# Expert stage of a hybrid trunk: TensorE's weighted sums follow VectorE's dots at a larger distance from the 10th to the 150th v row

## The edit

Three things. The table of lags gets two early points in place of one: the lag climbs from 28 to 52 over the first 24 v rows (before: to 50 over 50 rows), is 58 at row 72, and falls to 45 at row 200 as before. The reciprocal of the gate's total on VectorE is made 13 slots after the choice of its head instead of 7. And for v rows below 72 GpSimd asks for four more u rows ahead of each v row.

```diff
-LAGS = ((0, 28), (50, 50), (200, 45), (300, 30), (320, 30), (371, 13), (384, 13))
+LAGS = ((0, 28), (24, 52), (72, 58), (200, 45), (300, 30), (320, 30), (371, 13), (384, 13))
...
 def gate_slot(t, h):
-    return 4 if (t, h) < (0, 2) else choice_slot(t, h) + 7
+    return 4 if (t, h) < (0, 2) else choice_slot(t, h) + 13
...
             for n in range(HEADS * PK):
-                while asked < min(HEADS * PK, slot_at(max(0, n - RV)) + min(n, RV) + 1):
+
+                ahead = 5 if n < 72 else 1
+                while asked < min(HEADS * PK, slot_at(max(0, n - RV)) + min(n, RV) + ahead):
                     if asked == 4:
                         take(pool, ("qq", 0, 3))
                     gather_u(asked)
```

## The computation

```python
q = jnp.einsum('nd,dk->nk', xb, wq).reshape(P_TOK_BLOCK, P_HEADS, 2, P_DKEY // 2)
s = jnp.einsum('nhcd,hckd->nhck', q, subkeys)
sv, si = lax.top_k(s, P_TOPK)
...                                     # 16 experts of 16384 for each of 8 heads
g = jax.nn.softmax(fv, axis=-1)
ue = u[eidx]                            # rows of 1024 floats
ve = v[eidx]
act = jax.nn.gelu(jnp.einsum('nd,nhkd->nhk', xb, ue), approximate=False)
return jnp.einsum('nhk,nhkd->nd', (g * act), ve)
```

## The kernel as it stood

| | before |
|---|---|
| median of 3 runs | 1197.85 us (1196.71 to 1198.52) |
| profiled execution | 1200.51 us, span in the trace 1197.7 us |
| TensorE busy | 1052.0 us, 88% |
| VectorE busy | 794.2 us, 66% |
| GpSimd busy | 735.5 us, 61% |
| ScalarE busy | 363.4 us, 30% |
| DMA moved | 468.12 MB, mean 391 GB/s |
| of it indirect gathers | 402.70 MB |

### One profiled run, no edit

The page is one execution under the profiler, slowest core; times in us unless marked ns, Lnnn a source line. Parts: engine busy times, 40 slices in busy tenths (PEclk is TensorE's granted clock), DMA queues, the critical chain, the costliest instruction groups (busy, mean ns, idle before and its releaser), DMA issues.

```text
span 1197.7 us, 11355 instructions
## 1 busy us (share of the span) xinstructions
PE 1052.0 (88%) x3311; PEld 514.8 (43%) x3311; DVE 794.2 (66%) x1943; ACT 363.4 (30%) x853; POOL 735.5 (61%) x774
## 2 busy tenths in 40 slices
PE   9999999998958988987979899997788788778886
PEld 5768465665424533433535346442223222223332
DVE  2638986998666677997546574784664664774344
ACT  2535235325232343332312323321213212222120
POOL 0003555567646677777646566776776777776774
PEclk9999999999989999999989999999999999999999
DMA  9956999899999999999999999999999999999997
GB/s 373 410 211 235 404 409 396 320 389 409 406 401 409 400 410 408 410 408 409 406 412 408 409 409 366 404 409 414 409 410 410 409 410 409 409 409 395 409 409 291
DMA packets 125628, 468.12 MB, mean 391 GB/s; under 512 B 14072, under 2 KB 17152, under 8 KB 123392
## 3 DMA queue, kind: packets, MB, share of 16 engines
q0 software_dynamic: 110592, 402.70, 85.1%
q1 hardware_dynamic: 14976, 64.70, 13.6%
HBM read 462.86 MB, written 4.42 MB: 390 GB/s over the span
## 4 chain that ended last, share of the span: by engine, by line
PE 37%; DMA 29%; POOL 14%; DVE 12%; issue 7%; ACT 1%; POOLq 0%; DVEq 0%; SPq 0%; ACTq 0%
DMA UV<-in_p_v,EIDX 16%; PE PSUM L1976 15%; DMA UV<-in_p_u,EIDX 12%; POOL UV L579 7%; POOL UV L564 6%; PE PSUM L1556 6%; DVE UV L1473 5%; PE PSUM L1565 3%; PE PSUM L1755 3%; PE PSUM L1729 2%; PE PSUM L1570 1%; PE PSUM L1577 1%; PE PSUM L1772 1%; DVE SEL L213 1%; DVE SEL L219 1%
## 5 line engine op out<-in xcount | busy, mean ns | idle before, releaser
L1976 PE MATMUL PSUM<-UV,DIAG 128*128 128x512 f32 x1500 | 726.7, 616 | 127.0 <-DMA UV<-in_p_v,EIDX 121.3
L1473 DVE CUSTOM_DVE_ANT_0 UV<-UV,PSUM 128x1024 f32<-128x1024 f32 x384 | 464.6, 1218 | 303.1 <-DMA UV<-in_p_u,EIDX 299.3
L564 POOL DMA_INDIRECT UV<-in_p_u,EIDX x384 | 366.4, 954 | 239.6 <-issue 98.4
L1976 PEld LDWEIGHTS PSUM<-UV,DIAG 128*128 128x128 f32 x1500 | 265.6, 191 | 526.8 <-DMA UV<-in_p_v,EIDX 301.8
L579 POOL DMA_INDIRECT UV<-in_p_v,EIDX x376 | 360.0, 957 | 206.2 <-PE PSUM L1976 130.5
L999 ACT ACTIVATE DIAG<-CST,WGT 128x128 f32<-128x128 f32 x375 | 149.3, 401 | 687.0 <-PE PSUM L1976 686.3
L1556 PE MATMUL PSUM<-WR,XW 128*128 128x512 f32 (+1 forms) x128 | 50.6, 554 | 0.1
L1565 PE MATMUL PSUM<-XW,WR 128*128 128x256 f32 x192 | 42.3, 379 | 0.0
L1565 PEld LDWEIGHTS PSUM<-XW,WR 128*128 128x128 f32 x192 | 36.5, 190 | 6.8 <-issue 1.9
L1556 PEld LDWEIGHTS PSUM<-WR,XW 128*128 128x128 f32 x128 | 24.2, 190 | 25.3 <-issue 22.7
L1473 DVE DVE_READ_ACCUMULATOR2_ANT DOTS<- 128x1 f32 x384 | 31.6, 82 | 0.0
(11 more groups left out here) (292 smaller groups left out, 828.1 us busy)
## 6 DMA issues: line engine op xcount, KB each, us to landing
WR<-in_w_o SPq DMA_DIRECT2D x13, 512.0 KB, 9.0
UV<-in_p_u,EIDX POOLq DMA_INDIRECT x384, 10.9
UV<-in_p_v,EIDX POOLq DMA_INDIRECT x384, 10.9
WR<-in_p_wq SPq DMA_DIRECT2D x10, 512.0 KB, 7.3
UV<-in_w_o SPq DMA_DIRECT2D x2, 2048.0 KB, 14.3
UV<-in_p_wq SPq DMA_DIRECT2D x2, 2048.0 KB, 9.7
WR<-in_w_B SPq DMA_DIRECT2D x2, 2048.0 KB, 8.6
UV<-in_w_B SPq DMA_DIRECT2D x4, 512.0 KB, 6.7
```

What stands on the lines that cost most here:

```text
L564: nc.gpsimd.indirect_dma_start(UBUF[n % RU], None, a["p_u"], bass.IndirectOffsetOnAxis(EIDX[:, n:n + 1], 0)).then_inc(u_got[n % RU], 16)
L1473: v.tensor_tensor_reduce(out=row, in0=row, in1=XNP, scale=1.0, scalar=0.0, op0=ALU.mult, op1=ALU.add, accum_out=DOTS[:, i % 2, s:s + 1]).t ...
L1976: ins = mm(bank[6 + k][:, :], DIAG[:, m % ND, :], VBUF[m % RV][:, k * 512:(k + 1) * 512], start=False, stop=m % SLOTS == SLOTS - 1 or m == ...
```

## Measured

Change in run time: +0.59%.

The changed kernel takes 1204.34 us (median of 8 runs, 1201.74 to 1207.19); the kernel before took 1196.77 us beside it (median of 8, 1195.45 to 1198.52). The ratio is 1.0059, interval 1.0045 to 1.0074: slower by 7.6 us, where 1194.0 us was forecast.

A forecast was written before the change was run, and what follows sets the result against it. TensorE was taken to bound the kernel from about 100 to 280 us, transfers everywhere else. 15.5 us less TensorE work minus 11.5 us deferred transfer gave 4 us: 1197.9 - 4 = 1193.9, said as 1194.0 us, range 1188.5 to 1200.0.

The forecast's parts named there:

- The 4 us that the larger lag was to gain before 300 us: Early windows: 15.5 us less TensorE work minus 11.5 us of deferred DMA transfer gains 4 us, if VectorE follows.
- the four extra u rows were priced at nothing: The u rows asked for earlier were said to keep the DMA queue filled; the sum has no term for them.
- 9 sums less before slot 76 take 15.5 us off the binding engine: TensorE, busy without a gap from about 100 to 280 us: about 9 sums fewer at 1.72 us, 15.5 us.
- 9 v rows take 11.5 us off the DMA: Before slot 76: 9 v rows at 1.28 us leave the DMA's queue, 11.5 us, and come back later where TensorE has room.
- The step that VectorE follows, but will be the next limit: The 4 us gain needs VectorE to follow; it has slack from 150 to 300 us but is 95% busy in 220 to 240.
- 11.9 us of waits for u rows and 5.5 us for a gate: VectorE's slack from 150 to 300 us; the later gate slot takes the 5.5 us away, some slack can't be reached.
- The u rows asked for earlier keep the queue filled while TensorE is in a piece of projection.: Early u row requests fill the DMA's queue during TensorE's projection pieces of 6.91 us; no separate gain given.
- The way to the other side: Strongest way to a slower result: VectorE stays full, the DMA empties, deferred transfer is lost; 1202.5 us, chance of slower 0.17.
- Its first two steps: VectorE, full where the DMA starves, doesn't speed up; fewer v rows per dot empty the DMA, extra u rows hold v rows back.
- half of the deferred 11.5 us lost at the end: Last step of the slower case: half of the put-off 11.5 us of v row transfer is lost at the end, 1202.5 us.

## Review

### Why the prediction was wrong

**What failed.** Two steps. The 4 us that the larger lag was to gain before 300 us didn't come: 10.6 us of transfer are lost there against 8.8, since VectorE took over as the limit. And the four extra u rows were priced at nothing: with them 6.5 us of transfer are lost at 380 to 460 us, against 0.8 us before.

**What the loss is.** The change is slower because its two larger parts don't go together. The new lags alone took 1197.8 us and the four extra u rows alone 1194.6 us, beside 1196.8 us of the kernel before; both together, with the later gates, took 1204.3 us. The main cause is that u rows are still four further ahead than before, or are just being given back, when the engines are full at 380 to 460 us: without the extra rows the new lags (with the later gates) lose 0.8 us of transfer there and take 1197.1 us, with them they lose 6.5 us and take 1204.3 us. Given back at the 40th v row instead of the 72nd, with nothing else changed, the kernel took 1198.2 us: 6.1 of the 7.6 us are back. This late cost is nearly the same with the old lags (5.7 us of transfer with the extra rows alone, 5.9 with the later gates too). There an early gain of 5.3 us pays for it; with the new lags that gain is missing.

**The step that 9 sums less before slot 76 take 15.5 us off the binding engine, 9 v rows take 11.5 us off the DMA, and the difference of 4 us is gained.** The 11.5 us were about right, the 15.5 us weren't reached. From the start of dot 35 to that of dot 76, by VectorE's timeline and the v gathers that GpSimd issued meanwhile:

```
                     us      v gathers
before              113.7    30
new lags alone      106.3    22
changed kernel      105.0    21
extra u rows alone  110.5    29
```

The changed kernel passes this stretch 8.7 us faster and asks for nine v rows fewer in it, 9 x 1.28 = 11.5 us of transfer. Counted from the start of the launch and with the u rows, it begins dot 76 at 283.6 us against 294.2, 10.6 us earlier, with 113 gathers asked for against 122, again 11.5 us. By either count the gain doesn't exceed the debt. With the extra u rows alone dot 76 begins at 287.7 us, 6.5 us earlier, with the same 122 gathers: a gain without a debt. TensorE was indeed relieved: it is busy 32.6 of 40 us in 260 to 300 us, against 36.5 of before. VectorE took over as the bound: from dot 50 to dot 64 it needs 36.1 us in the changed kernel and 36.9 us before, 2.6 us a dot whichever the lags, and it is busy 39.0 of the 40 us from 260 on. A larger lag puts fewer v rows beside each dot (7 and not 10 in those 14 dots), and while the dots set the pace that leaves the DMA emptier: 380 GB/s in 260 to 300 us, where the kernel before has 409.

**The step that VectorE follows, but will be the next limit.** The gain of 4 us was given on the condition that VectorE follows, and there the sum failed. The condition was named, and priced as if it took nothing of the 4 us. VectorE was 96% busy in 220 to 240 us before; of the slack it was credited with, 11.9 us of waits for u rows and 5.5 us for a gate, nothing lay there. The gate's wait did go, and a wait of 7.1 us for the GELU of a head took its place. ScalarE makes it in order, and in 180 to 300 us it waits 71.7 us for sums of TensorE; that these held the GELU up is argued.

**"The u rows asked for earlier keep the queue filled while TensorE is in a piece of projection."** True with the old lags: the extra rows alone cut the transfer lost in 180 to 300 us from 8.8 to 3.5 us. Not true with the new ones, where 10.6 us are lost with the extra rows and 9.7 without: VectorE is 91% busy there with either, against 84% before, and has little use for earlier rows.

**What wasn't looked at.** The prediction named what the extra rows do where they are asked for and never what they do where they are given back. Between two v rows GpSimd asks for about one u row; to give back four it must ask for four v rows nearly on end, each after another of TensorE's sums, or leave the u ring full when VectorE next waits. Both happened at 380 to 460 us: in the changed kernel VectorE waited 12.4 us for ScalarE after dot 121 and GpSimd stood 9.5 us with it; when the rows were given back at the 60th v row, GpSimd stood 1.6 + 3.1 + 1.4 us at TensorE's sums instead and the kernel took 1202.9 us.

**The way to the other side** was told so: VectorE doesn't speed up, fewer v rows per dot leave the DMA emptier and the four rows hold v rows back, and half of the deferred transfer is lost at the end, 1202.5 us. It had a chance of 0.17 and lay outside the range that ended at 1200.0. Its first two steps are near what happened. Its third, half of the deferred 11.5 us lost at the end, isn't: from 1000 to 1190 us the changed kernel's DMA is no emptier than before (406 against 402 GB/s). Nor does its sum come out: half of 11.5 us on 1197.9 is 1203.6, not 1202.5. That the time lay near 1204.3 is luck.

**What stays open.** The two traces hold 3.6 of the 7.6 us. There is one trace of each kernel, so how often the DMA loses 3.5 us at 700 to 760 us, as in the trace of before, or some 5 us at 600 to 660 us, isn't known. The latter goes with the new lags: it is in three of their six traces and in none of the four with the old ones. The five executions of the changed kernel with a mean granted clock of 0.983 or more took 1201.7 to 1203.7 us, the other five 1203.9 to 1207.2 us, so some 2 of the 7.6 us (an estimate from these two groups) may belong to it. The wait at dot 121 couldn't be taken away cleanly: with VectorE's work moved five slots later, TensorE waited for it instead and the kernel took 1207.1 us. So it isn't shown how the 6 us divide between that wait and the giving back.

### What to carry to other kernels

A prefetch that runs further ahead for a while has to be given back. Cost the place where it is, and put it where every engine has room: with the old lags, giving four rows back at the 40th v row and not at the 72nd took the kernel from 1194.6 to 1192.3 us. (In its trace 5.1 us of transfer come back at 380 to 460 us and 2.3 us are lost again at 700 to 760 us.) When two engines are both full, work taken from one is worth only the slack of the other; if it is a transfer that is put off as well, compare the time won by a fixed piece of work with the transfers owed at that piece (8.7 to 10.6 against 11.5 us here). Two settings that are harmless or good alone (1197.8 and 1194.6 us) can cost 7.6 us together (with the later gates, which do no harm beside either), so try them as a table of four and not one after the other.

### What the runs showed of the hardware

TensorE's granted clock entered the spread of the times. In the kernel whose extra rows ended at the 60th v row, windows of the trace:

```profile
600.00:610.00 10.00, 6.54 (x16) 2.60 (x14) 5.77 (x16) 2.48 (x7) 7.73 (x8) 0.94 1.01 415
610.00:620.00 10.00, 7.17 (x17) 3.52 (x17) 3.50 (x7) 2.58 (x6) 4.32 (x6) 0.72 1.03 412
620.00:630.00 10.00, 8.89 (x24) 5.77 (x25) 3.69 (x6) 0.40 (x1) 2.29 (x3) 0.62 1.03 410
630.00:640.00 10.00, 10.00 (x26) 5.96 (x25) 3.84 (x7) 2.30 (x4) 3.75 (x4) 0.52 0.91 345
640.00:650.00 10.00, 10.00 (x48) 6.42 (x47) 2.46 (x4) 2.20 (x5) 5.69 (x7) 1.00 0.92 315
```

TensorE was idle for 3.5 and 2.8 us of two windows of 10 us, waiting for v rows, and the granted clock fell to 0.52 of full speed, which as a mean is nearly all of a window at the 1.2 GHz level. It got through half as many matmul records in 630 to 640 us (26) as in the next window at 2.4 GHz (48), and 5.4 us of transfer were lost in 600 to 660 us behind its late sums. The traces with VectorE's work moved and with the rows given back at the 40th v row show the same: windows of 10 us at 0.51 and 0.50, and 5.1 and 5.0 us lost. The changed kernel's own trace has 0.83 at 610 to 630 us, is back at 1.00 when TensorE has no gap any more, and loses nothing there. The Trainium skill (TensorE: Matmul & The Clock Gate, What's actually happening) says that the clock is granted at one of two levels only; the 0.52 agrees as a mean over time at both.

The ten executions of that kernel fall in two groups by their mean granted clock: five at 0.981 to 0.985 took 1199.6 to 1201.2 us, five at 0.972 to 0.980 took 1204.6 to 1209.5 us. Over all kernels, 13 of the 54 executions with the new lags have a mean granted clock below 0.980, and none of the 81 with the old lags measured beside them. So in these three traces a wait that is hidden behind the transfers costs some 5 us later, where TensorE meets the next full stretch at the lower clock. That this is also what parts the two groups of times is likely and not shown: no kernel has a trace from each group.
